# The decay loop of a gated-linear-attention stage written as a software pipeline one step deep (eight cores, Trainium2)

## The chip, the cores and the metric

One Trainium2 chip, all 8 cores, one launch. Each core computes one of eight batch entries by itself; nothing is exchanged between cores. The metric is the device time of the slowest core, in microseconds (us). Engine names are those of the profile: PE (matrix), ACT (scalar), DVE (vector), POOL (general purpose), SP (its queue issues DMAs).

## What is computed

An encoder block: RMS norm, two token mixers side by side (bidirectional chunked gated linear attention, GLA, and latent attention), one output projection, then a mixture of 32 experts, of which each token takes two. The change lies in the decay and gate part of GLA:

```python
lg_f = log_sigmoid(g_lr_f @ gla_gk_fwd_w + gla_gk_fwd_b) / 16      # and lg_b, backward in time
b = cumsum(g.reshape(B, H, n, C, DK), axis=3)                      # within chunks of C = 64
b_ref = b[:, :, :, C // 2 - 1:C // 2, :]
q_rel = qc * exp(b - b_ref)
k_rel = kc * exp(b_ref - b)
...
o_gla = rms_norm(o_gla, gla_out_gain) * silu(g_gate)
```

## The kernel before

The kernel is written engine by engine, with each instruction's waits on semaphores by hand; every engine works through its own list in order. A core goes through five stages: the input projections (`*_proj`), the gate stage (`*_gate`), attention with the GLA states woven in (`*_att`), the output projection with routing (`*_out`) and the experts (`*_exp`). Between the first two, and between attention and output, all engines meet at a barrier.

The gate stage is what the change touches. Its first half is a loop over n = 0 to 7: g = n // 2 is a block of 512 tokens, hp = n % 2 a pair of heads (128 channels). Each step handles two directions d (0 forward, 1 backward).

- PE (`pe_gate`): for even n the low-rank projection of block g into bank 0 (L672, 8 matmuls). Then the decay projection z, one float32 matmul for each d, into bank 1 + d (L678); then q into bank 3 + hp (L683) and k into bank 5 + hp (L688), 8 matmuls each.
- ACT (`act_gate`): copies the low-rank result to `lrT` (L709). Softplus in two steps for each d: Exp from the bank into `Gt[d]` (L716) and Ln in place (L719). Then, from the centred cumulative sum, `Ep` = exp(+) and `Em` = exp(-) for each d (L728, L729), and a copy of k into `kS` (L734), between the two directions.
- DVE (`dve_gate`): for each d the cumulative sum of `Gt[d]` into `Ft[d]` (L757, a scan with the mask `smask`), small copies of chunk ends and middles (L760, L762, L767), and subtractions (L763 for d = 0; L765 and L769 for d = 1). Then the two products qr = q times Ep (L774), which read q from PSUM. L778 to L783 after the loop build `alp`, the decay from chunk to chunk.
- POOL (`pool_gate`): in each step it starts two DMAs that convert expert weights to bf16 in DRAM (`w_bf`, in `stage_w`, L314) and forms the two products kr = kS times Em (L800). The conversions go on in attention (`pool_att`).

There is one `Gt` and one `Ft` for each direction, so the Exp of step n may only start when step n - 1 has read them:

```python
if n:
    e.wait_ge(s("a_e"), 4 * (n - 1) + 2 * d_ + 2)   # Ep, Em of step n - 1 are done
    e.wait_ge(s("v_d"), k - 1)                      # its last subtraction is done
```

The second half is the gate projection: 16 groups of 8 matmuls over 128 tokens each (L698), alternately into banks 7 and 6, and for each group a Silu on ACT into `hT` (L739). Group i waits for the Silu of group i - 2, and group 0 for the last `kS`. Attention's scores use banks 0 to 3, and before its first one PE waits for the last Exp, `kS` and qr. `sp_att` loads three constants (`goc` last) once the 16 Silus are done.

Of the kernel before, what the change touches and what calls it, by code (L numbers as in the profile page):

```python
# [8 lines left out]
F32 = mybir.dt.float32  # L9
# [3 lines left out]
AF = mybir.ActivationFunctionType  # L13
# [44 lines left out]
def build():  # L58
# [38 lines left out]
    with contextlib.ExitStack() as es:  # L97
# [556 lines left out]
        def sp_gate(e):  # L654
# [4 lines left out]
                        in_=bass.AP(zero_d, 0, [[0, NDUM // 128], [HW, 128], [1, HW]])).then_inc(s("d_cgla"), 16)  # L659
            e.dma_start(out=zb[:, 0:4], in_=zb_d[:, :]).then_inc(s("d_cgla"), 16)  # L660

        def pe_gate(e):
            e.wait_ge(s("d_wgla"), 32)
            e.wait_ge(s("d_cgla"), 80)
            for n in range(8):
                g, hp = divmod(n, 2)
                gs_ = slice(g * 512, (g + 1) * 512)
                if hp == 0:
                    if g:
                        e.wait_ge(s("a_lr"), g)  # L670
                    for kc in range(8):
                        ins = e.matmul(P[0][96:128, :], lhsT=wlr[:, kc, :], rhs=hT[:, kc, gs_], start=kc == 0, stop=kc == 7)  # L672
                    ins.then_inc(s("p_lr"), 1)
# [18 lines left out]
            e.wait_ge(s("a_kS"), 8)  # L692
            for i in range(NT):
                tsl = slice(i * 128, (i + 1) * 128)
                if i >= 2:
                    e.wait_ge(s("a_sg"), i - 1)
                for kc in range(8):
                    ins = e.matmul(P[7 - i % 2][:, :], lhsT=hT[:, kc, tsl], rhs=wg[:, kc, :], start=kc == 0, stop=kc == 7)  # L698
                ins.then_inc(s("p_g"), 1)

        def act_gate(e):
            e.wait_ge(s("v_yy"), 3)
            for n in range(8):
                g, hp = divmod(n, 2)
                if hp == 0:
                    e.wait_ge(s("p_lr"), g + 1)
                    if g >= 2:
                        e.wait_ge(s("p_z"), 4 * (g - 1))
                    e.activation(out=lrT[g % 2][96:128, :], in_=P[0][96:128, :], func=AF.Copy).then_inc(s("a_lr"), 1)  # L709
                for d_ in range(2):  # L710
                    k = 2 * n + d_
                    e.wait_ge(s("p_z"), k + 1)
                    if n:
                        e.wait_ge(s("a_e"), 4 * (n - 1) + 2 * d_ + 2)
                        e.wait_ge(s("v_d"), k - 1)
                    e.activation(out=Gt[d_][:, :], in_=P[1 + d_][:, :], func=AF.Exp, scale=-1.0,  # L716
                                 bias=zb[:, 4 + d_ * 2 + hp:5 + d_ * 2 + hp]).then_inc(s("a_es"), 1)
                    e.wait_ge(s("a_es"), k + 1)
                    e.activation(out=Gt[d_][:, :], in_=Gt[d_][:, :], func=AF.Ln, bias=1.0).then_inc(s("a_g2"), 1)  # L719
                for d_ in range(2):  # L720
                    k = 2 * n + d_
                    src = Gt[0] if d_ == 0 else Ft[1]
# [7 lines left out]
                    if d_ == 0:  # L730
                        e.wait_ge(s("p_gq"), 2 * n + 2)
                        if n:
                            e.wait_ge(s("g_kr"), 2 * n)
                        e.activation(out=kS[:, :], in_=P[5 + hp][:, :], func=AF.Copy).then_inc(s("a_kS"), 1)  # L734
            e.wait_ge(s("v_yy"), 7)
            e.activation(out=alp[:, :, :], in_=alp[:, :, :], func=AF.Exp, scale=-1.0 / 16).then_inc(s("a_cs"), 1)
            for i in range(NT):
                e.wait_ge(s("p_g"), i + 1)
                e.activation(out=hT[:, 0:4, i * 128:(i + 1) * 128], in_=P[7 - i % 2][:, :].rearrange("p (h n) -> p h n", h=4),  # L739
                             func=AF.Silu).then_inc(s("a_sg"), 1)  # L740

        def dve_gate(e):
            e.wait_ge(s("d_cgla"), 80)
            e.tensor_scalar(out=zb[:, 4:8], in0=zb[:, 0:4], scalar1=-1.0, scalar2=None, op0=ALU.mult).then_inc(s("v_yy"), 1)
            e.wait_ge(s("g_set"), 3)
            for n in range(8):
# [1243 lines left out]
```

## Time and profile before

| | us |
|---|---|
| median of 3 runs | 1142.21 (1135.25 to 1144.6) |
| the profiled execution, its own time | 1141.62 |
| its span, first to last instruction of its slowest core (core 2) | 1140.0 |
| spans of the 8 cores | 1098.8 to 1140.0 |
| loop of the gate stage, core 2 | 235.0 to 322.5 |
| gate projections, core 2 | 317.8 to 352.4 |

The page of the profile gives busy time for each engine, the chain of work that ended last, and groups of instructions by line. A busy share over the whole span says little, since the stages have different limits, so the gate stage is read from the timeline and from windows. The clock column is the granted clock of TensorE, 1.00 for 2.4 GHz and 0.50 for 1.2 GHz, as a mean over the window. Times of a row are microseconds from the span's start.

### The profile page before, as it was taken

To read this page: it belongs to the slowest core of one execution; us is meant where nothing else is said; L and a number is where in the kernel's file an instruction comes from. 1 tells how busy PE (TensorE), PEld (TensorE's weight loads), DVE (VectorE), ACT (ScalarE), POOL (GpSimd) and SP (SyncE) were. 2 spreads that over 40 slices of the span, in tenths; PEclk is the share of its full clock that TensorE was granted. 3 is DMA by queue.
4 is the path that set the end of the run, shared out by engine and by line. 5 is a ranking of instruction groups with operands and counts; after the bars stand their busy time and mean duration, and the time that the engine had idled before them with its cause. 6 is when DMAs were issued, how large, how long until landed. Compare 5 with 4: busy or idle time off the path is not lost.

```text
span 1140.0 us, 21320 instructions; the slowest of 8 cores (1098.8 to 1140.0 us)
## 1 busy us (share of the span) xinstructions
PE 754.8 (66%) x6718; PEld 457.1 (40%) x6770; DVE 434.9 (38%) x980; ACT 551.7 (48%) x919; POOL 377.5 (33%) x544
## 2 busy tenths in 40 slices
PE   0467765066887899999999946774075755675471
PEld 0244443022334555555555523333054643454341
DVE  1467775035630444544443403276411211121120
ACT  1477775035534898899877822343032312232130
POOL 1244455013312763333333100005642333333350
PEclk9999996568887998999988887886577878787885
DMA  9569865816522789999999668989659999999975
GB/s 156 126 119 149 139 119 93 116 27 105 100 37 41 114 109 111 116 113 158 111 123 125 82 179 252 326 266 149 77 146 245 248 247 262 252 247 251 266 137 104
DMA packets 58325, 175.05 MB, mean 154 GB/s; under 512 B 11413, under 2 KB 11925, under 8 KB 57685
## 3 DMA queue, kind: packets, MB, share of 16 engines
q0 software_dynamic: 27680, 90.89, 52.5%
q1 hardware_dynamic: 27081, 73.35, 23.5%
q10 hardware_dynamic: 3456, 9.44, 2.7%
q8 instruction: 59, 0.97, 0.4%
q14 instruction: 49, 0.40, 0.1%
HBM read 198.47 MB, written 85.71 MB: 249 GB/s over the span
## 4 chain that ended last, share of the span: by engine, by line
PE 36%; DMA 30%; issue 11%; DVE 10%; ACT 7%; POOL 3%; SPq 1%; DVEq 0%; ACTq 0%; POOLq 0%
PE pb L987 10%; DMA out<-yq,LQ 8%; DMA hs<-h_rows,LT 8%; PE pb L1003 5%; DMA X<-x 4%; ACT pbuf L1030 3%; DMA zb<-gk_b 3%; PE pb L1536 3%; DMA gcol<-g_col 3%; PE pb L698 2%; PE pb L1229 2%; DMA xt<-x 2%; POOL lists L1215 1%; DMA ent<-c_ent 1%; PE pb L678 1%
## 5 line engine op out<-in xcount | busy, mean ns | idle before, releaser
L1030 ACT ACTIVATE pbuf<-pb 128x1024 bf16<-128x1024 f32 x256 | 254.9, 1022 | 48.7 <-PE pb L987 41.2
L987 PE MATMUL pb<-qhT,khT 96*128 96x512 bf16 x512 | 165.7, 406 | 7.4 <-ACT pbuf L1030 4.2
L1003 PEld LDWEIGHTS pb<-vo,pbuf 128*128 128x128 bf16 x2048 | 102.9, 101 | 79.6 <-issue 27.1
L1585 ACT ACTIVATE xT<-pb 128x1024 bf16<-128x1024 bf16 x32 | 32.7, 1023 | 184.9 <-PE pb L1513 184.9
L1003 PE MATMUL pb<-vo,pbuf 128*128 128x65 bf16 x2048 | 111.0, 198 | 8.1 <-issue 7.5
L314 POOL DMA_DIRECT2D w_bf<-w_exp x96 | 51.8, 541 | 165.9 <-PE pb L987 113.0
L1453 POOL DMA_INDIRECT out<-yb,LT x32 | 50.9, 1590 | 159.6 <-DVE yb L1630 84.8
L1536 PE MATMUL pb<-xT,wsl 128*128 128x160 bf16 x1024 | 97.2, 258 | 0.0
L1536 PEld LDWEIGHTS pb<-xT,wsl 128*128 128x128 bf16 x1024 | 88.7, 111 | 10.9 <-issue 5.3
L1630 DVE TENSOR_SCALAR yb<-pb,LT 128x512 f32<-128x512 f32 x32 | 24.0, 751 | 141.0 <-PE pb L1547 141.0
L1229 PE MATMUL pb<-wo,hT 128*128 128x512 bf16 x248 | 65.5, 424 | 17.4 <-DVE X L1321 15.9
L1215 POOL DMA_INDIRECT lists<-ent,posA x32 | 32.0, 999 | 121.0 <-DVE posA L1421 112.2
L1287 ACT ACTIVATE hb<-X 128x1024 bf16<-128x1024 f32 x16 | 16.9, 1057 | 78.8 <-DVE X L1321 77.1
L1522 PE MATMUL pb<-ident,hq 128*128 128x128 bf16 x64 | 7.7, 295 | 71.4 <-DMA hq<-h_rows,LQ 71.4
L1513 PE MATMUL pb<-ident,hs 128*128 128x128 bf16 x256 | 25.5, 258 | 42.1 <-DMA hs<-h_rows,LT 42.1
L800 POOL TENSOR_TENSOR kr<-kS,Em 128x512 bf16<-128x512 f32 x16 | 20.1, 1267 | 95.0 <-ACT kS L734 86.5
L1229 PEld LDWEIGHTS pb<-wo,hT 128*128 128x128 bf16 x256 | 26.2, 106 | 51.2 <-issue 30.1
L1321 DVE TENSOR_TENSOR X<-X,pb 128x512 f32<-128x512 f32 x32 | 20.8, 685 | 62.3 <-DMA X<-x 30.5
L987 PEld LDWEIGHTS pb<-qhT,khT 96*128 96x128 bf16 x512 | 32.5, 99 | 29.5 <-issue 13.8
L873 POOL TENSOR_SCALAR Sb<-Tb,alp 128x128 bf16<-128x128 f32 x62 | 36.5, 600 | 16.0 <-DVE Tb L848 8.6
L1513 PEld LDWEIGHTS pb<-ident,hs 128*128 128x128 bf16 x256 | 19.9, 117 | 52.5 <-issue 52.5
L368 PE MATMUL pb<-ident,hb 128*128 128x128 bf16 x128 | 11.8, 247 | 43.6 <-DVE hb L512 43.5
(270 smaller groups left out, 1497.2 us busy)
## 6 DMA issues: line engine op xcount, KB each, us to landing
w_bf<-w_exp POOLq DMA_DIRECT2D x96, 512.0 KB, 8.7
wsl<-w_bf SPq DMA_DIRECT2D x104, 384.0 KB, 20.9
wsl<-w_bf ACTq DMA_DIRECT2D x24, 384.0 KB, 16.3
xt<-x SPq DMA_DIRECT2D x16, 512.0 KB, 7.1
X<-x SPq DMA_DIRECT2D x16, 512.0 KB, 11.9
out<-X SPq DMA_DIRECT2D x16, 512.0 KB, 8.0
h_rows<-hb SPq DMA_DIRECT2D x16, 256.0 KB, 6.2
wo<-w_out POOLq DMA_DIRECT2D x1, 2048.0 KB
```

The source lines that it names most:

```text
L314: e.dma_start(out=wbf[e_ * 128:(e_ + 1) * 128, c * 2048:(c + 1) * 2048], in_=bass.AP(wexp_d, e_ * 128 * 6144 + c * 2048, [[6144, 128], [1, ...
L873: e.tensor_scalar(out=dst, in0=Tst[hp][(k - 1) % 2][:, :], scalar1=alp[:, d_ * 2 + hp, prev:prev + 1], scalar2=None, op0=ALU.mult).then_in ...
L987: ins = e.matmul(PA[n % 2][:, kt * 512:(kt + 1) * 512], lhsT=khT[0:96, h, k * 128:(k + 1) * 128], rhs=qhT[0:96, h, qb * 512:(qb + 1) * 512 ...
L1003: ins = e.matmul(P[4 + par][:, q * 66:q * 66 + 65], lhsT=pbuf[m % 4][:, kt * 512 + q * 128:kt * 512 + (q + 1) * 128], rhs=vo[:, k, h, 0:65 ...
L1030: e.activation(out=pbuf[n % 4][:, :], in_=PA[n % 2][:, :], func=AF.Exp, scale=scale).then_inc(s("a_p"), 1)
L1215: e.indirect_dma_start(out=lst[:, :], out_offset=bass.IndirectOffsetOnAxis(ap=posA[:, k, t:t + 1], axis=0), in_=ent[:, t, k, :], in_offset ...
L1229: ins = e.matmul(P[bk][:, :], lhsT=mixT[:, kc, tsl], rhs=wo[:, kc, ch * 512:(ch + 1) * 512], start=kc == 0, stop=kc == 7)
L1453: e.indirect_dma_start(out=out_d[:, :], out_offset=bass.IndirectOffsetOnAxis(ap=LT[:, ORDER[i], 0:1], axis=0), in_=yb[:, b, :], in_offset= ...
L1513: ins = e.transpose(out=pv[:, kc, :], in_=hsB[:, i % NHS, kc * 128:(kc + 1) * 128], identity=ident[:, :])
L1536: ins = e.matmul(P[2 + m][:, f * CAP:(f + 1) * CAP], lhsT=wv[:, kc, m * 256 + f * 128:m * 256 + (f + 1) * 128], rhs=xT[:, i % 8, kc, :], s ...
L1585: e.activation(out=xT[:, i % 8, :, 0:MAIN], in_=Pb[tr_no(i) % 2][:, :].rearrange("p (c n) -> p c n", c=8), func=AF.Copy).then_inc(s("a_xT" ...
L1630: e.tensor_scalar(out=yb[:, i % NYB, 512:1024], in0=P[5][:, :], scalar1=LTg[:, ORDER[i], 1:2], scalar2=None, op0=ALU.mult).then_inc(s("v_y ...
```

## The change

The loop is turned into a pipeline: while q, k, the exponentials and the products of step n are worked on, the decay projection, softplus and scans of step n + 1 are already issued. `Gt` and `Ft` exist twice for each direction (index n % 2), so their wait reaches back two steps. PE issues z(n + 1), the next low-rank projection, then q(n) and k(n). ACT issues the softplus of n + 1 as Exp, Exp, Ln, Ln, then `lrT`, `kS(n)` and the four exponentials of n. DVE issues the scans of n + 1 ahead of the two qr of n. POOL's loop is as before. The gate projections rotate over the banks 7, 0, 6, 5 and wait for the Silu of four groups back; only group 2 waits for the last `kS`. Attention waits in addition for the Silu of group 13, the last in bank 0.

```diff
-        Gt = [A("Gt%d" % i, [128, 512], F32) for i in range(2)]
-        Ft = [A("Ft%d" % i, [128, 512], F32) for i in range(2)]
+        Gt = [[A("Gt%d_%d" % (i, d_), [128, 512], F32) for d_ in range(2)] for i in range(2)]
+        Ft = [[A("Ft%d_%d" % (i, d_), [128, 512], F32) for d_ in range(2)] for i in range(2)]
...
+        WGB = (7, 0, 6, 5)
...
+            low_rank(0)
+            decay(0)
+            for n in range(8):
+                g, hp = divmod(n, 2)
+                gs_ = slice(g * 512, (g + 1) * 512)
+                if n + 1 < 8:
+                    decay(n + 1)
+                if hp == 0 and g < 3:
+                    low_rank(g + 1)
                 if n >= 2:
                     e.wait_ge(s("v_qr"), 2 * (n - 1))
...
-                if i >= 2:
-                    e.wait_ge(s("a_sg"), i - 1)
+                if i == 1:
+                    e.wait_ge(s("a_lr"), 4)
+                if i == 2:
+                    e.wait_ge(s("a_kS"), 8)
+                if i >= 4:
+                    e.wait_ge(s("a_sg"), i - 3)
...
+            def softplus(n):
+                hp = n % 2
+                for d_ in range(2):
+                    e.wait_ge(s("p_z"), 2 * n + d_ + 1)
+                    if n >= 2:
+                        if d_ == 0:
+                            e.wait_ge(s("a_e"), 4 * (n - 2) + 2)
+                        else:
+                            e.wait_ge(s("v_d"), 2 * (n - 2) + 2)
...
+            low_rank(0)
+            softplus(0)
             for n in range(8):
                 g, hp = divmod(n, 2)
...
+                if n + 1 < 8:
+                    softplus(n + 1)
+                if hp == 0 and g < 3:
+                    low_rank(g + 1)
+                e.wait_ge(s("p_gq"), 2 * n + 2)
+                if n:
+                    e.wait_ge(s("g_kr"), 2 * n)
+                e.activation(out=kS[:, :], in_=P[5 + hp][:, :], func=AF.Copy).then_inc(s("a_kS"), 1)
...
+            scans(0)
+            for n in range(8):
+                g, hp = divmod(n, 2)
+                if n + 1 < 8:
+                    scans(n + 1)
...
+            e.wait_ge(s("a_sg"), 14)
```

On ACT, step n = 2 before: each direction's Exp and Ln, then the exponentials with `kS` between them. `Gt`, `Ft`, `Ep` and `Em` are named with the direction here.

```order
L716 ACTIVATE Gt_59_101<-pb,zb_113 128x512 [waits p_z,a_e,v_d]
L719 ACTIVATE Gt_59_101<-Gt_59_101 128x512 [waits a_es]
L716 ACTIVATE Gt_60_102<-pb,zb_113 128x512 [waits p_z,a_e,v_d]
L719 ACTIVATE Gt_60_102<-Gt_60_102 128x512 [waits a_es]
L728 ACTIVATE Ep_63_105<-Gt_59_101 128x512 [waits v_d,v_qr,g_kr]
L729 ACTIVATE Em_65_107<-Gt_59_101 128x512
L734 ACTIVATE kS_109<-pb 128x512 [waits p_gq,g_kr]
L728 ACTIVATE Ep_64_106<-Ft_62_104 128x512 [waits v_d,v_qr,g_kr]
L729 ACTIVATE Em_66_108<-Ft_62_104 128x512
```

The same place now: the softplus written is that of step 3, into the second pair of tiles, and the exponentials are those of step 2.

```order
L735 ACTIVATE Gt_0_61_103<-pb,zb_117 128x512 [waits p_z,a_e]
L735 ACTIVATE Gt_1_62_104<-pb,zb_117 128x512 [waits p_z,v_d]
L739 ACTIVATE Gt_0_61_103<-Gt_0_61_103 128x512 [waits a_es]
L739 ACTIVATE Gt_1_62_104<-Gt_1_62_104 128x512 [waits a_es]
L724 ACTIVATE lrT_76_118<-pb 32x512 [waits p_lr,p_z]
L752 ACTIVATE kS_113<-pb 128x512 [waits p_gq,g_kr]
L761 ACTIVATE Ep_67_109<-Gt_0_59_101 128x512 [waits v_d,v_qr,g_kr]
L762 ACTIVATE Em_69_111<-Gt_0_59_101 128x512
L761 ACTIVATE Ep_68_110<-Ft_1_64_106 128x512 [waits v_d,v_qr,g_kr]
L762 ACTIVATE Em_70_112<-Ft_1_64_106 128x512
```

What moved: the softplus of the next step stands ahead of `kS` and all four exponentials, and its wait for `v_d` is one of two steps back.

On DVE, step n = 1 before: both scans and what follows them, then the two qr of the same step.

```order
L757 SCALAR_TENSOR_TENSOR Ft_61_103<-smask_112,Gt_59_101 128x512 [waits a_g2,a_e]
L760 COPY end_111<-Ft_61_103 128x8 [waits v_scan]
L762 COPY mid_110<-Ft_61_103 128x8
L763 TENSOR_TENSOR Gt_59_101<-Ft_61_103 128x512
L757 SCALAR_TENSOR_TENSOR Ft_62_104<-smask_112,Gt_60_102 128x512 [waits a_g2,a_e]
L760 COPY end_111<-Ft_62_104 128x8 [waits v_scan]
L765 TENSOR_TENSOR Gt_60_102<-Ft_62_104,Gt_60_102 128x512
L767 COPY mid_110<-Gt_60_102 128x8 [waits v_scan]
L769 TENSOR_TENSOR Ft_62_104<-Gt_60_102 128x512 [waits v_end]
L774 SCALAR_TENSOR_TENSOR qr_99<-pb,Ep_63_105 128x512 [waits p_gq,a_e]
L774 SCALAR_TENSOR_TENSOR qr_99<-pb,Ep_64_106 128x512 [waits p_gq,a_e]
```

The same place now: the scans of step 2 into the first pair of tiles, then the qr of step 1.

```order
L785 SCALAR_TENSOR_TENSOR Ft_0_63_105<-smask_116,Gt_0_59_101 128x512 [waits a_g2,a_e]
L788 COPY end_115<-Ft_0_63_105 128x8 [waits v_scan]
L790 COPY mid_114<-Ft_0_63_105 128x8
L791 TENSOR_TENSOR Gt_0_59_101<-Ft_0_63_105 128x512
L785 SCALAR_TENSOR_TENSOR Ft_1_64_106<-smask_116,Gt_1_60_102 128x512 [waits a_g2,a_e]
L788 COPY end_115<-Ft_1_64_106 128x8 [waits v_scan]
L793 TENSOR_TENSOR Gt_1_60_102<-Ft_1_64_106,Gt_1_60_102 128x512
L795 COPY mid_114<-Gt_1_60_102 128x8 [waits v_scan]
L797 TENSOR_TENSOR Ft_1_64_106<-Gt_1_60_102 128x512 [waits v_end]
L807 SCALAR_TENSOR_TENSOR qr_99<-pb,Ep_67_109 128x512 [waits p_gq,a_e]
L807 SCALAR_TENSOR_TENSOR qr_99<-pb,Ep_68_110 128x512 [waits p_gq,a_e]
```

What moved: the qr stand behind the scans of the next step, so DVE has work while ACT forms the exponentials.

## Rows read from the trace of the kernel before

**Rows 1.** Windows by stage, core 2: stretch, length, busy time by engine, clock, DMA share, GB/s.

```profile
235.00:322.60 87.60, 70.56 (x203) 25.33 (x208) 54.22 (x91) 44.79 (x76) 27.10 (x30) 0.79 0.48 84
322.60:352.40 29.80, 26.60 (x114) 11.44 (x115) 0.50 (x4) 11.04 (x18) 0.00 (x0) 0.94 0.00 1
352.40:663.50 311.10, 280.30 (x3450) 172.23 (x3450) 139.20 (x350) 260.24 (x290) 123.48 (x201) 0.92 0.86 110
663.50:1140.00 476.50, 268.51 (x2182) 182.31 (x2214) 126.56 (x293) 118.04 (x193) 143.10 (x121) 0.78 0.89 218
```

**Rows 2.** Chain of waits around the gate stage: start, length, what.

```profile
199.77 35.11 DMA zb<-gk_b
235.02 3.59 PE pb L672 x8
...
239.42 3.75 PE pb L678 x4
...
353.38 5.45 DMA goc<-gla_out_gain
```

**Rows 3.** Timeline of two steps (n = 2 and 3): start, length, what, idle time before.

```profile
264.16 1.22 DVE L757 TENSOR_TENSOR_SCAN Ft<-smask,Gt 128x512 f32<-128x512 bf16 x1 [4.18 <-ACT Gt L719]
...
269.15 0.68 DVE L774 SCALAR_TENSOR_TENSOR qr<-pb,Ep 128x512 bf16<-128x512 f32 x1
...
269.35 1.98 PE L678 MATMUL pb<-lrT,waug 32*128 32x512 f32 x4
...
271.26 1.90 PE L683 MATMUL pb<-hT,wqk 128*128 128x512 bf16 x8
...
273.00 1.89 PE L688 MATMUL pb<-hT,wqk 128*128 128x512 bf16 x8
...
274.82 1.90 PE L672 MATMUL pb<-hT,wlr 128*32 128x512 bf16 x8
...
281.05 3.50 PE L678 MATMUL pb<-lrT,waug 32*128 32x512 f32 x4 [4.33 <-ACT lrT L709]
```

**Rows 4.** Windows within the gate stage, the granted clock at either level.

```profile
235.00:247.00 12.00, 10.82 (x21) 3.61 (x23) 3.87 (x8) 4.37 (x7) 0.00 (x0) 0.50 0.00 0
247.50:260.50 13.00, 8.52 (x34) 3.20 (x32) 9.07 (x15) 7.41 (x13) 5.43 (x6) 1.00 0.45 82
319.00:322.00 3.00, 3.00 (x9) 1.04 (x8) 2.67 (x5) 1.15 (x2) 0.88 (x2) 0.50 0.55 109
```

**Rows 5.** Timeline of POOL and DVE where they meet, in steps 2, 3 and 7.

```profile
268.44 0.17 DVE L767 COPY mid<-Gt 128x8 f32<-128x8 f32 x1
...
276.94 1.26 POOL L800 TENSOR_TENSOR kr<-kS,Em 128x512 bf16<-128x512 f32 x1 [3.06 <-ACT kS L734]
277.01 1.22 DVE L767 COPY mid<-Gt 128x8 f32<-128x8 f32 x1
...
321.26 1.26 POOL L800 TENSOR_TENSOR kr<-kS,Em 128x512 bf16<-128x512 f32 x1 [2.12 <-ACT Em L729]
321.31 1.30 DVE L778 TENSOR_TENSOR alp<-mid,end 128x62 f32<-128x62 f32 x1
...
322.53 0.21 DVE L779 TENSOR_TENSOR alp<-end,mid 128x62 f32<-128x62 f32 x1
```

**Rows 6.** Timeline of ACT and PE at the loop's end and in the gate projections.

```profile
324.99 1.09 ACT L739 ACTIVATE hT<-pb 128x512 bf16<-128x512 f32 x2
...
351.80 0.60 ACT L739 ACTIVATE hT<-pb 128x512 bf16<-128x512 f32 x1 [1.13 <-PE pb L698]
...
317.82 5.30 PE L698 MATMUL pb<-wg,hT 128*128 128x512 bf16 x16 [1.99 <-ACT kS L734]
325.73 1.86 PE L698 MATMUL pb<-wg,hT 128*128 128x512 bf16 x4 [2.61 <-ACT hT L739]
```

**Rows 7.** Windows at the end of attention.

```profile
640.00:650.00 10.00, 9.77 (x132) 6.22 (x131) 4.75 (x13) 9.55 (x13) 2.62 (x5) 1.00 0.64 83
650.00:660.00 10.00, 8.65 (x108) 5.27 (x108) 4.18 (x8) 9.91 (x13) 1.60 (x1) 1.00 0.01 2
```

More of the change, by code:

```diff
@@ L664, in pe_gate, with low_rank, decay @@
             e.wait_ge(s("d_cgla"), 80)
-            for n in range(8):
-                g, hp = divmod(n, 2)
[L667 to L673, printed above, removed]
+            def low_rank(g):
+                if g:
+                    e.wait_ge(s("a_lr"), g)
+                for kc in range(8):
+                    ins = e.matmul(P[0][96:128, :], lhsT=wlr[:, kc, :], rhs=hT[:, kc, g * 512:(g + 1) * 512], start=kc == 0, stop=kc == 7)
+                ins.then_inc(s("p_lr"), 1)
+            def decay(n):
+                g, hp = divmod(n, 2)
                 e.wait_ge(s("a_lr"), g + 1)
@@ L691, in pe_gate @@
             e.wait_ge(s("d_wg"), 16)
-            e.wait_ge(s("a_kS"), 8)
             for i in range(NT):
                 tsl = slice(i * 128, (i + 1) * 128)
-                if i >= 2:
-                    e.wait_ge(s("a_sg"), i - 1)
+                if i == 1:
[4 more added lines that the diff above has]
+                    e.wait_ge(s("a_sg"), i - 3)
                 for kc in range(8):
-                    ins = e.matmul(P[7 - i % 2][:, :], lhsT=hT[:, kc, tsl], rhs=wg[:, kc, :], start=kc == 0, stop=kc == 7)
+                    ins = e.matmul(P[WGB[i % 4]][:, :], lhsT=hT[:, kc, tsl], rhs=wg[:, kc, :], start=kc == 0, stop=kc == 7)
                 ins.then_inc(s("p_g"), 1)
@@ L702, in act_gate, with low_rank @@
             e.wait_ge(s("v_yy"), 3)
+            def low_rank(g):
+                e.wait_ge(s("p_lr"), g + 1)
+                if g >= 2:
+                    e.wait_ge(s("p_z"), 4 * (g - 1))
+                e.activation(out=lrT[g % 2][96:128, :], in_=P[0][96:128, :], func=AF.Copy).then_inc(s("a_lr"), 1)
+            def softplus(n):
[7 more added lines that the diff above has]
+                            e.wait_ge(s("v_d"), 2 * (n - 2) + 2)
+                    e.activation(out=Gt[n % 2][d_][:, :], in_=P[1 + d_][:, :], func=AF.Exp, scale=-1.0,
+                                 bias=zb[:, 4 + d_ * 2 + hp:5 + d_ * 2 + hp]).then_inc(s("a_es"), 1)
+                for d_ in range(2):
+                    e.wait_ge(s("a_es"), 2 * n + d_ + 1)
+                    e.activation(out=Gt[n % 2][d_][:, :], in_=Gt[n % 2][d_][:, :], func=AF.Ln, bias=1.0).then_inc(s("a_g2"), 1)
@@ L703, in act_gate @@
+            low_rank(0)
+            softplus(0)
             for n in range(8):
                 g, hp = divmod(n, 2)
[L705 to L709, printed above, removed]
+                if n + 1 < 8:
[6 more added lines that the diff above has]
+                e.activation(out=kS[:, :], in_=P[5 + hp][:, :], func=AF.Copy).then_inc(s("a_kS"), 1)
@@ L710, in act_gate @@
                 for d_ in range(2):
                     k = 2 * n + d_
[L712 to L722, printed above, removed]
+                    src = Gt[n % 2][0] if d_ == 0 else Ft[n % 2][1]
                     sgn = -1.0 if d_ == 0 else 1.0
@@ L729, in act_gate @@
                     e.activation(out=Em[d_][:, :], in_=src[:, :], func=AF.Exp, scale=-sgn / 16).then_inc(s("a_e"), 1)
[L730 to L734, printed above, removed]
             e.wait_ge(s("v_yy"), 7)
@@ L738, in act_gate @@
                 e.wait_ge(s("p_g"), i + 1)
-                e.activation(out=hT[:, 0:4, i * 128:(i + 1) * 128], in_=P[7 - i % 2][:, :].rearrange("p (h n) -> p h n", h=4),
+                e.activation(out=hT[:, 0:4, i * 128:(i + 1) * 128], in_=P[WGB[i % 4]][:, :].rearrange("p (h n) -> p h n", h=4),
                              func=AF.Silu).then_inc(s("a_sg"), 1)
@@ L745, in dve_gate, with scans @@
             e.wait_ge(s("g_set"), 3)
-            for n in range(8):
+            def scans(n):
                 g, hp = divmod(n, 2)
-                gs_ = slice(g * 512, (g + 1) * 512)
                 for d_ in range(2):
@@ L751, in dve_gate @@
                     dh = d_ * 2 + hp
-                    G, F = Gt[d_], Ft[d_]
+                    G, F = Gt[n % 2][d_], Ft[n % 2][d_]
                     Gv, Fv = c64(G[:, :]), c64(F[:, :])
                     e.wait_ge(s("a_g2"), k + 1)
-                    if n:
-                        e.wait_ge(s("a_e"), 4 * (n - 1) + 2 * d_ + 2)
+                    if n >= 2:
+                        e.wait_ge(s("a_e"), 4 * (n - 2) + 2 * d_ + 2)
                     e.tensor_tensor_scan(out=F[:, :], data0=smask[:, :], data1=G[:, :], initial=0.0, op0=ALU.mult,
@@ L769, in dve_gate @@
                         e.tensor_tensor(out=Fv, in0=Gv, in1=per_chunk(G, 32), op=ALU.subtract).then_inc(s("v_d"), 1)
+            scans(0)
[3 more added lines that the diff above has]
+                    scans(n + 1)
                 for d_ in range(2):
-                    k = 2 * n + d_
                     e.wait_ge(s("p_gq"), 2 * n + 1)
                     e.wait_ge(s("a_e"), 4 * n + 2 * d_ + 1)
-                    e.scalar_tensor_tensor(out=qr[:, d_ * 2 + hp, gs_], in0=P[3 + hp][:, :], scalar=0.125, in1=Ep[d_][:, :],
+                    e.scalar_tensor_tensor(out=qr[:, d_ * 2 + hp, g * 512:(g + 1) * 512], in0=P[3 + hp][:, :], scalar=0.125, in1=Ep[d_][:, :],
                                            op0=ALU.mult, op1=ALU.mult).then_inc(s("v_qr"), 1)
```

## The prediction

> **What bounds the kernel now.** I read first the windows by stage, since the change touches the gate stage alone [rows 1]. Its loop takes 87.6 us, and no engine is busy throughout: PE 70.6, DVE 54.2, ACT 44.8, POOL 27.1 us. The gate projections behind it take 29.8 us, of which PE is busy 26.6. The reader is to see two kinds of time: a loop in which work goes round between the engines, and a tail that PE sets.
>
> Second, the chain of waits [rows 2]. It enters the stage by a DMA that lands at 235.0, 35 us after the barrier; the change doesn't touch what is ahead of it. From there PE works through a low-rank projection (3.59 us) and the first decay pair (3.75 us). Behind the stage stands a DMA of 5.45 us, issued when the last Silu is done; it moves with it.
>
> Third, the timeline of two steps [rows 3]. From the first decay pair's scan at 264.16 through the next to 281.05, when the following block's decay begins: PE had been idle 4.33 us for `lrT`. Eight steps in 87.5 us (235.0 to 322.5) are 10.9 us for a step, the filling included. PE does nothing because the low-rank copy stands behind all exponentials on ACT, and softplus waits in one tile for them too. The scan waited 4.18 us for its Ln in turn. So the loop is a latency chain, as the change supposes.
>
> Fourth, the clock [rows 4]. PE runs at 1.2 GHz until 247, at 2.4 GHz in 247.5 to 260.5, and falls again behind idle time: after the 1.99 us ahead of 317.82 the window 319 to 322 is at 1.2 GHz [rows 4, 6].
>
> **The floor of each engine for one step.** All from rows at 2.4 GHz: PE 1.91 (decay pair, 269.35 to 271.26) + 1.74 (q, to 273.00) + 1.82 (k, to 274.82) + 0.95 (half a low-rank projection of 1.90) = 6.4 us [rows 3]. DVE: 264.16 to 269.15 is 4.99 us for both scans and their company, and two qr of 0.68 make 1.4: 6.4 us. ACT: 44.8 / 8 = 5.6 us. POOL: 27.1 / 8 = 3.4 us [rows 1]. Three engines lie within 0.8 us of each other, so a pipeline one deep can't go below 6.4 us, and what matters is what disturbs DVE and PE.
>
> **What disturbs DVE.** A copy of 8 columns takes 0.17 us at 268.44, but 1.22 us at 277.01, where POOL had begun its product at 276.94: it ends as POOL ends. The small addition at 321.31 takes 1.30 us beside POOL's product of 1.26 us, its twin at 322.53 takes 0.21 [rows 5]. So such a DVE instruction stands still for the whole POOL product, at 1.05 to 1.09 us. Before, POOL's products mostly met an idle DVE; in the new order DVE has scans(n + 1) to do just when ACT delivers `Em(n)` and POOL starts. The cost of two products for a step lies between 0 (each finds DVE at qr, which reads PSUM, or the other way round POOL waits at no cost) and 2 x 1.05 = 2.1 us. I take 2.1: the qr fill 1.4 of 6.4 us, and all else DVE does goes from SBUF to SBUF as the two disturbed instructions do.
>
> The Trainium skill, page "SBUF — State Buffer", section "Who interferes with whom", says that DVE and GpSimd share one pair of ports as an exclusive lock, that a DVE copy in a two-port mode or a DVE instruction with two SBUF inputs contends with a GpSimd instruction that reads SBUF, and that whichever issues second is blocked for the other's whole length; with at most one SBUF input and outside these modes there is no contention. The trace agrees in both instances [rows 5]; it shows none for a scan. By this rule scans, copies and subtractions all count, 8.5 us a step; by the rows alone, for copies and small additions only, it could be as little as 6.4.
>
> **The sum.** Filling: as before to 243.2 (239.42 + 3.75). Then the decay pair of step 1 at half clock, 3.75 us, to 247.0. The next low-rank projection, 3.59 at half clock or 1.90 at full: before, the clock rose at 247 behind q matmuls, here only decay matmuls stand ahead of it, so I take 3.59, to 250.5. q and k: 1.74 + 1.82, to 254.1. `kS`, one exponential, and the first qr starts at 255.4 (for the terms of about 0.6 I use the Silu's length [rows 6]). DVE's scans of step 1 are done by 253.6 and don't hold it.
>
> Steady state: 6.4 + 2.1 = 8.5 us; six steps later the qr of step 6 starts at 306.4. Draining: that qr, four exponentials of step 7, the last product of POOL: 0.7 + 2.2 + 0.2 + 1.3 = 4.4, to 310.8. Before it was 322.5 (321.26 + 1.26). The loop gives 11.7 us.
>
> Tail: from the loop's end to the first Silu 2.5 us (322.5 to 324.99: `alp`, its exponential, a table load), unchanged, so 313.3, its end 313.9. Meanwhile four groups are finished instead of two: q(7) waits for the qr of step 5, done at 299.3, k(7) ends at 302.9, and four groups at 1.73 (0.60 + 1.13 from one Silu to the next [rows 6]) at 309.8. Twelve are left, 20.7 us. PE has then been idle for 4.1 us, and I add 1.7 us, the difference of one group at 1.2 GHz, since behind the idle 2.61 ahead of 325.73 4 matmuls took 1.86. Last group 336.3, last Silu 337.0, against 352.4: the tail gives 3.7, both together 15.4 us.
>
> What lies behind it shifts as a whole. Attention is 311 us, ACT busy 260 and PE 280 of it [rows 1]; nothing in it is tied to absolute time except the weight conversions, whose DMAs fill the engines. They end at about 647, 16 us ahead of attention's end [rows 7]. Even if none of them came earlier, attention could still end at 648.1, so this cover just holds. They should come earlier too: in the loop the DMA share is 0.48 and in the tail 0.00 [rows 1]; 0.48 x 87.6 = 42 us of transfers fit in 76 us of loop.
>
> At nothing I cost: the doubled tiles (memory only); the earlier `kS` (ACT has 5.6 of 8.5 us; behind it wait the exponentials, for which DVE doesn't ask before its scans are done); attention's wait for Silu 13 (groups 14 and 15 are then still on PE for 3.4 us, the Silu is 0.6). If the cover of `kS` went, the exponentials and so qr would be later by up to its 0.6 us a step, 4 us in all.
>
> So 1141.6 - 15.4 = 1126.2 for the profiled execution; that lies 0.6 under the median, so 1126.8 for a median.
>
> **Rivals.**
> - A, the port costs little: products of POOL fall beside qr, or only the tiny copies suffer. Step 6.4 us, first qr at 253.7 with the clock up earlier, loop end about 296.1, gain 26.4 + 3.7 = 30.1: 1112. For: scans show no such length; one product of 1.26 fits beside two qr. Against: DVE would have to be free of everything else at the right moment seven times. With one product hidden, 7.4 us a step: 1120. And if the conversions didn't move, no more than 16.5 us could be had: 1126.
> - B, slower: TensorE stays at 1.2 GHz through the loop. DVE-bound steps leave PE idle 8.5 - 6.4 = 2.1 us in each, about what preceded the fall at 319. At half clock PE needs 3.75 + 2.5 x 3.59 = 12.7 us for a step; its queue from 243.2 (7 decay pairs, 3 low-rank, 16 groups: 26.2 + 10.8 + 57.4) ends at 337.6, the 16 groups of the tail follow at 1.73 each to 365.3, and the last Silu ends at 366, 13.6 us late: 1156. It decides from where over 70% of PE's work is at half clock, since 6.4 x 1.7 is the 10.9 us of now. Against: at half clock there is no idle time left, and every such stretch before ended by itself under load.
> - C, partly given back: stretches at half clock in the loop's gaps, the cover of the conversions, or attention starting in a worse phase return half of it: 1134 to 1137. For: attention loses time to such stretches today (clock 0.92 as a mean). The change not doing what it says is no great part of this: the order on ACT and DVE shows scans(n + 1) ahead of qr(n).
>
> **Chances.** Forecast, about 8.5 us a step: 0.62, with 1117 to 1133 as its own range. A 0.16, B 0.06, C 0.16. A measurement here tells about 1% from no change, 11.4 us. Faster by more than that: 0.54 of the forecast's cases and all of A, 0.70; within 1%: 0.08 + 0.16 = 0.24; slower 0.06. The range from 1109 to 1137 takes in both ends of the port's cost and most of C, and leaves out B.
>
> **What would show it.** Right: steps of 8.0 to 9.0 us between the first qr of each step; POOL's products with DVE instructions of 1.2 us or more beside them, scans among them; the last Silu 13 to 18 us earlier from the DMA that starts the stage; attention and what follows of the same length. Steps near 6.4 us would show the port's cost wrong (A); half the stage at 1.2 GHz would be B; a stage shorter by 15 and a span that isn't would be C. The forecast is wrong if the stage from 235 to the last Silu isn't shorter by at least 10 us.

## The result and the profile after

The changed kernel takes 1123.79 us as a median of 10 runs (1116.79 to 1132.66), the kernel before 1139.82 us (10 runs). The ratio is 0.9855, with a 95% interval of 0.9821 to 0.989: 16 us less, where 15.4 were forecast. Ratios here leave out executions in which one die was longer at a lower clock, or whose time was over 1.5% above the fastest of the same kernel; by that e5 below keeps too few for a ratio, e6 keeps three of its seven executions and e10 two of seven.

The slowest core of the profiled execution is now core 7 (span 1116.3 us). Before it was core 2, so core 2 comes first, where the rows of before are from. Windows by stage, core 2 of the kernel after, cut at the end of DVE's last qr, at the last Silu and behind attention (columns as in [rows 1]):

```profile
235.30:309.10 73.80, 66.23 (x216) 24.81 (x217) 58.85 (x90) 42.22 (x76) 28.25 (x29) 0.85 0.65 76
309.10:335.00 25.90, 23.21 (x107) 10.17 (x105) 1.72 (x4) 10.80 (x18) 1.29 (x2) 1.00 0.46 71
335.00:646.50 311.50, 279.13 (x3454) 172.10 (x3454) 140.54 (x352) 260.58 (x290) 123.51 (x201) 0.93 0.86 110
646.50:1111.90 465.40, 269.97 (x2210) 179.75 (x2210) 125.41 (x291) 117.95 (x193) 143.09 (x121) 0.79 0.90 224
```

The first cut lies 1.3 us ahead of the end of POOL's last product, which closed the loop in [rows 1]:

```profile
307.89 2.50 POOL L833 TENSOR_TENSOR kr<-kS,Em 128x512 bf16<-128x512 f32 x2 [4.49 <-ACT Em L762]
```

Cut there as before, the loop shrank from 87.5 (235.02 to 322.52) to 75.1 us (235.30 to 310.39), and what is between it and the last Silu from 29.9 to 24.6. Busy times of ACT (44.8 to 42.2) and DVE (54.2 to 58.9) are nearly the old ones: the same work lies closer together, and DVE has grown by what it is held up. Attention takes 309.1 us from the last Silu to the last exponential, against 310.4.

From the last exponential to the last instruction core 2 takes 467.8 us instead of 477.2, and that isn't the change's doing. Core 2 processes an overflow tile at the end of the experts stage (`hq` by `fent`) both before and now, and no other core does. As a mean over the eight cores of the two profiled executions that part is 456.4 us before and 457.2 after, and attention 312.5 and 313.4. The stage is 17.6 us shorter as a mean, it starts 1.3 us later, and a core's whole span is 14.6 us shorter (1116.6 to 1102.0): the gain was made in the gate stage and most of it passed on. The other 3 us are less than what one core differs from the next.

The chain of waits, core 2, answers to [rows 2]. The same DMA starts the stage, at 235.30 instead of 235.02, and the DMA behind it is as long as it was:

```profile
198.47 36.69 DMA zb<-gk_b
235.30 3.58 PE pb L672 x8
239.70 7.16 PE pb L681 x8
...
336.01 5.47 DMA goc<-gla_out_gain
```

The timeline of one step on the slowest core (core 7) shows what sets its length; DVE first, then POOL and PE:

```profile
281.05 1.28 DVE L807 SCALAR_TENSOR_TENSOR qr<-pb,Ep 128x512 bf16<-128x512 f32 x2
282.25 1.22 DVE L785 TENSOR_TENSOR_SCAN Ft<-smask,Gt 128x512 f32<-128x512 bf16 x1
283.56 0.99 DVE L788 COPY end<-Ft 128x8 f32<-128x8 f32 x1
284.47 0.16 DVE L790 COPY mid<-Ft 128x8 f32<-128x8 f32 x1
284.55 1.77 DVE L791 TENSOR_TENSOR Gt<-Ft 128x512 f32<-128x512 f32 x1
286.24 1.21 DVE L785 TENSOR_TENSOR_SCAN Ft<-smask,Gt 128x512 f32<-128x512 bf16 x1
287.55 0.17 DVE L788 COPY end<-Ft 128x8 f32<-128x8 f32 x1
287.63 0.69 DVE L793 TENSOR_TENSOR Gt<-Ft,Gt 128x512 f32<-128x512 f32 x1
288.43 0.17 DVE L795 COPY mid<-Gt 128x8 f32<-128x8 f32 x1
288.53 0.69 DVE L797 TENSOR_TENSOR Ft<-Gt 128x512 f32<-128x512 f32 x1
289.14 1.28 DVE L807 SCALAR_TENSOR_TENSOR qr<-pb,Ep 128x512 bf16<-128x512 f32 x2
...
283.17 2.59 POOL L833 TENSOR_TENSOR kr<-kS,Em 128x512 bf16<-128x512 f32 x2 [4.50 <-ACT Em L762]
...
290.56 2.83 PE L696 MATMUL pb<-hT,wqk 128*128 128x512 bf16 x8 [2.57 <-DVE qr L807]
```

From one pair of qr (281.05) to the next (289.14) are 8.1 us. The steps before it took 9.96, 7.85 and 8.08 us, those behind it 8.28 and 8.07. DVE has no idle time in it: each row starts as the one before ends. But the `end` copy takes 0.99 us where [rows 5] have 0.17 for such a copy, and the first subtraction 1.77 us where the second takes 0.69. Both stand beside POOL's two products, 2.59 us from 283.17. PE waits for DVE's qr, 2.57 us ahead of 290.56; it is no longer the one that is waited for, as in [rows 3]. A scan meets a product too, two steps earlier, and there it is POOL that waits: two products take 3.89 us instead of 2.5.

```profile
268.39 1.22 DVE L785 TENSOR_TENSOR_SCAN Ft<-smask,Gt 128x512 f32<-128x512 bf16 x1
...
268.53 3.89 POOL L833 TENSOR_TENSOR kr<-kS,Em 128x512 bf16<-128x512 f32 x2 [2.96 <-ACT Em L762]
```

The first of these steps is longer for another reason, here on core 2: DVE waits 1.56 us for ACT, whose softplus of step 2 stands behind the four exponentials of step 0.

```profile
255.44 0.69 DVE L807 SCALAR_TENSOR_TENSOR qr<-pb,Ep 128x512 bf16<-128x512 f32 x1 [0.53 <-ACT Ep L761]
...
258.72 1.22 DVE L785 TENSOR_TENSOR_SCAN Ft<-smask,Gt 128x512 f32<-128x512 bf16 x1 [1.56 <-ACT Gt L739]
...
265.39 1.27 DVE L807 SCALAR_TENSOR_TENSOR qr<-pb,Ep 128x512 bf16<-128x512 f32 x2
```

The clock (windows, core 7) stays at 2.4 GHz for 40 us of loop, across one gap of PE of 1.2 us, and falls to 1.2 GHz after the gap of 2.57 us and again after one of 2.98, for 3.4 us each. Before, on core 2, it was at 1.2 GHz for 6.8 us in every second step, from about 261, 282 and 302, of which [rows 4] show none.

```profile
250.50:291.00 40.50, 36.74 (x139) 14.32 (x138) 36.49 (x56) 27.36 (x51) 19.95 (x20) 1.00 0.77 91
292.00:294.50 2.50, 2.50 (x8) 0.85 (x7) 2.50 (x3) 2.50 (x5) 2.50 (x3) 0.50 1.07 123
302.00:334.00 32.00, 29.52 (x138) 13.26 (x137) 7.73 (x14) 13.01 (x22) 3.62 (x5) 1.00 0.63 78
```

The loop's end and the tail, core 7, ACT first, then PE, answer to [rows 6]: four groups are ready when the first Silu comes, PE had idled 2.48 us, and from 313.19 on the twelve others run at 2.4 GHz without a gap (96 matmuls in 20.88 us).

```profile
312.45 2.06 ACT L767 ACTIVATE hT<-pb 128x512 bf16<-128x512 f32 x4
...
334.17 0.60 ACT L767 ACTIVATE hT<-pb 128x512 bf16<-128x512 f32 x1 [1.13 <-PE pb L714]
...
303.64 7.07 PE L714 MATMUL pb<-wg,hT 128*128 128x512 bf16 x32
313.19 20.88 PE L714 MATMUL pb<-wg,hT 128*128 128x512 bf16 x96 [2.48 <-ACT hT L767]
```

The weight conversions moved forward with everything else: on core 2 their DMAs end near 628 us and attention's last exponential at 644.1 (before, near 647 and at 662.8) [rows 7].

```profile
620.00:630.00 10.00, 8.32 (x110) 5.16 (x110) 3.07 (x6) 8.09 (x9) 0.00 (x0) 0.98 0.75 95
630.00:640.00 10.00, 8.73 (x97) 5.41 (x96) 4.18 (x8) 8.45 (x11) 1.60 (x1) 0.85 0.01 2
```

### The profile page after: what moved, and what is told of

It reads as the page before. It is cut to its first block, busy times and chain, and to the rows that moved or that the text cites. A ratio compares the mean times of both kernels' runs of the same rounds, so it can differ in the third digit from the quotient of the medians.

```text
span 1116.3 us, 21102 instructions; the slowest of 8 cores (1083.4 to 1116.3 us)
## 1 busy us (share of the span) xinstructions
PE 751.7 (67%) x6726; PEld 452.4 (41%) x6726; DVE 431.7 (39%) x940; ACT 548.0 (49%) x917; POOL 373.7 (33%) x538
## 4 chain that ended last, share of the span: by engine, by line
PE 34%; DMA 26%; DVE 11%; issue 11%; ACT 7%; SPq 5%; another core or an unknown queue 2%; POOL 2%; DVEq 1%; ACTq 0%; POOLq 0%
PE pb L1021 10%; DMA hs<-h_rows,LT 6%; DMA out<-yq,LQ 5%; PE pb L1037 5%; SPq L1210 4%; ACT pbuf L1064 3%; DMA zb<-gk_b 3%; DMA gcol<-g_col 3%; DMA X<-x 2%; PE pb L1263 2%; PE pb L714 2%; PE pb L1570 2%; DMA wsl<-w_bf 2%; DMA hq<-h_rows,LQ 1%
## 5 line engine op out<-in xcount | busy, mean ns | idle before, releaser
L1021 PE MATMUL pb<-qhT,khT 96*128 96x512 bf16 x512 | 170.4, 417 | 6.7 <-ACT pbuf L1064 4.4
L1037 PEld LDWEIGHTS pb<-vo,pbuf 128*128 128x128 bf16 x2048 | 106.0, 103 | 82.5 <-issue 32.0
L1037 PE MATMUL pb<-vo,pbuf 128*128 128x65 bf16 x2048 | 114.1, 201 | 9.2 <-issue 8.4
L1570 PE MATMUL pb<-xT,wsl 128*128 128x160 bf16 x1024 | 94.7, 254 | 7.4 <-DMA wsl<-w_bf 7.1
L1570 PEld LDWEIGHTS pb<-xT,wsl 128*128 128x128 bf16 x1024 | 85.9, 108 | 17.4 <-issue 11.4
L1263 PE MATMUL pb<-wo,hT 128*128 128x512 bf16 x256 | 68.9, 431 | 15.3 <-DVE X L1355 14.5
L1321 ACT ACTIVATE hb<-X 128x1024 bf16<-128x1024 f32 x16 | 16.9, 1057 | 78.3 <-DVE X L1355 73.5
L833 POOL TENSOR_TENSOR kr<-kS,Em 128x512 bf16<-128x512 f32 x16 | 22.5, 1423 | 78.3 <-ACT Em L762 78.3
L368 PE MATMUL pb<-ident,hb 128*128 128x128 bf16 x128 | 12.3, 252 | 43.5 <-DVE hb L512 43.5
```

The lines of the kernel that those rows point to most:

```text
L1021: ins = e.matmul(PA[n % 2][:, kt * 512:(kt + 1) * 512], lhsT=khT[0:96, h, k * 128:(k + 1) * 128], rhs=qhT[0:96, h, qb * 512:(qb + 1) * 512 ...
L1037: ins = e.matmul(P[4 + par][:, q * 66:q * 66 + 65], lhsT=pbuf[m % 4][:, kt * 512 + q * 128:kt * 512 + (q + 1) * 128], rhs=vo[:, k, h, 0:65 ...
L1263: ins = e.matmul(P[bk][:, :], lhsT=mixT[:, kc, tsl], rhs=wo[:, kc, ch * 512:(ch + 1) * 512], start=kc == 0, stop=kc == 7)
L1570: ins = e.matmul(P[2 + m][:, f * CAP:(f + 1) * CAP], lhsT=wv[:, kc, m * 256 + f * 128:m * 256 + (f + 1) * 128], rhs=xT[:, i % 8, kc, :], s ...
```

## The experiments

Each kernel is read by its stage: from the first low-rank matmul of the gate stage to the end of its last Silu, taken from the timeline of each core and given as a mean over the cores. It scatters by 1 to 2 us from core to core, the time of a whole run by 10 or more, so the stage decides and the time confirms. Before: 116.6 (115.2 to 117.5). After: 99.1 (97.9 to 100.0). The first Silu comes 89.3 us after the start before, 76.8 after.

My theory: the pipeline makes DVE the limit of a step, and its floor of 6.4 us isn't reached because DVE and POOL hold each other up whenever POOL reads SBUF. The rival: no such holding; DVE is full, or ACT's chain over `kS` sets the step.

**e1, POOL reads nothing.**

```diff
-                    e.tensor_tensor(out=kr[...], in0=kS[:, :], in1=Em[d_][:, :], op=ALU.mult).then_inc(s("g_kr"), 1)
+                    e.wait_ge(s("g_scr"), 2 * n + d_)
+                    e.memset(scr[:, :], 0.0).then_inc(s("g_scr"), 1)
+                    e.memset(kr[...], 0.0).then_inc(s("g_kr"), 1)
```

> The changed kernel, but POOL's two products kr = kS x Em of each step are replaced by two memsets each (128x512 bf16, one into a spare tile, one into kr): POOL reads nothing there, and the values of kr (so the GLA result) are left out. Theory (DVE is held while POOL reads SBUF): DVE's subtractions of 1.77 us go back to 0.69, the step falls from 8.1 to 8.3 us to 6.4 to 6.9 us, the first Silu comes at 62 to 67 us behind the stage's first matmul instead of 75.6 to 77.5, the stage takes 85 to 90 instead of 98 to 100 us, and the time is about 12 us under the changed kernel's, near 1112. Rival (DVE's long instructions come from something else, such as ACT and PE being busier): step, stage and time as in the changed kernel, 1124.

Stage 87.5 us, first Silu at 64.0 to 66.2, time 1111.38 us, ratio 0.9727 (0.9668 to 0.9787). The timeline of DVE, with a pair of memsets of POOL behind it:

```profile
275.78 1.28 DVE L808 SCALAR_TENSOR_TENSOR qr<-pb,Ep 128x512 bf16<-128x512 f32 x2
...
278.45 0.69 DVE L792 TENSOR_TENSOR Gt<-Ft 128x512 f32<-128x512 f32 x1
...
281.25 0.62 DVE L796 COPY mid<-Gt 128x8 f32<-128x8 f32 x1
281.35 0.69 DVE L798 TENSOR_TENSOR Ft<-Gt 128x512 f32<-128x512 f32 x1
281.96 1.28 DVE L808 SCALAR_TENSOR_TENSOR qr<-pb,Ep 128x512 bf16<-128x512 f32 x2
...
280.86 0.52 POOL L835 MEMSET scr<- 128x512 bf16 x1 [4.30 <-ACT Em L763]
281.32 0.52 POOL L836 MEMSET kr<- 128x512 bf16 x1
```

The subtractions are at 0.69 us again, and DVE's step is 6.2 us (275.78 to 281.96). Every second step is 6.6 us, since DVE then waits 0.3 to 0.4 us for ACT. Of the rows of this step only the copy `mid` is still longer, 0.62 us, and it costs nothing: the next subtraction starts 0.10 us behind its start, as ever. This fits the Trainium skill, page "SBUF — State Buffer", section "Who interferes with whom": a GpSimd instruction that only writes doesn't contend with a DVE instruction for its second input, but does with a copy in a two-port mode. The theory holds. But two memsets take 1.0 us, less than a product's 1.26, so by itself this run doesn't exclude the rival's chain over POOL and `kS`. The time is less sure than the stage here and in e8: with the GLA result left out the tokens are routed otherwise, and the overflow tile falls to core 3.

**e7, POOL reads twice as long.** The product is formed once into a spare tile and once into `kr`; ACT waits for both before it overwrites `kS` or `Em`.

```diff
+                    e.wait_ge(s("g_scr"), 2 * n + d_)
+                    e.tensor_tensor(out=scr[:, :], in0=kS[:, :], in1=Em[d_][:, :], op=ALU.mult).then_inc(s("g_scr"), 1)
                     e.tensor_tensor(out=kr[...], in0=kS[:, :], in1=Em[d_][:, :], op=ALU.mult).then_inc(s("g_kr"), 1)
```

> The changed kernel with each of POOL's products formed twice, once into a spare tile and once into kr, so POOL reads SBUF for 4 x 1.26 us a step instead of 2 x 1.26. Theory (DVE is held as long as POOL reads): the step grows by up to 2 x 1.05 = 2.1 us to 10.2 us, less where a product now falls beside the qr (1.2 us of a step): 9.2 to 10.4; stage 107 to 116 us, time near 1136. Rival (no holding; ACT's chain over kS only): POOL's 5.0 + 1.1 us fit in a step of 8.2, stage 98 to 102, time 1124 to 1127.

Stage 111.2 us, 12.1 more than in the changed kernel; ratio 0.996 (0.9891 to 1.0029), so the gain in time is gone or nearly, and of the 17.6 us in the stage two thirds are. The step is 8.9 us (qr at 297.32 and 306.26; the first two steps take 11.0 and 10.1), a little under the range I gave. In these rows the two engines hold each other by turns. POOL, then DVE:

```profile
289.54 1.26 POOL L838 TENSOR_TENSOR kr<-kS,Em 128x512 bf16<-128x512 f32 x1
...
292.79 2.24 POOL L837 TENSOR_TENSOR scr<-kS,Em 128x512 bf16<-128x512 f32 x1 [0.98 <-ACT Em L765]
294.99 1.78 POOL L838 TENSOR_TENSOR kr<-kS,Em 128x512 bf16<-128x512 f32 x1
...
289.57 2.31 DVE L788 TENSOR_TENSOR_SCAN Ft<-smask,Gt 128x512 f32<-128x512 bf16 x1
...
297.32 1.27 DVE L810 SCALAR_TENSOR_TENSOR qr<-pb,Ep 128x512 bf16<-128x512 f32 x2
...
306.26 1.28 DVE L810 SCALAR_TENSOR_TENSOR qr<-pb,Ep 128x512 bf16<-128x512 f32 x2
```

A scan that starts 0.03 us after a product takes 2.31 instead of 1.22 us: it is held as the copies are. And POOL's products of 1.26 us take 1.78 and 2.24. The rival, by which all this fits in 8.2 us, is out.

**e4, the products on DVE.** DVE reads k from PSUM, as it does q; `kS` and its copy on ACT go.

```diff
+                    e.wait_ge(s("p_gq"), 2 * n + 2)
+                    e.wait_ge(s("a_e"), 4 * n + 2 * d_ + 2)
+                    e.tensor_tensor(out=kr[...], in0=P[5 + hp][:, :], in1=Em[d_][:, :],
+                                    op=ALU.mult).then_inc(s("g_kr"), 1)
```

> The changed kernel with the two products kr moved from POOL to DVE, reading k from PSUM (so the copy kS is gone from ACT, and PE's k of step n waits for the products of step n - 2); POOL only starts its two weight copies a step. Theory (POOL's reading costs DVE 2.1 us a step): DVE's step is 4.99 + 4 x 0.64 = 7.6 us with nothing held, against 8.1 to 8.3 now; seven steps and a shorter drain (0.7 instead of 2.5 us for the last product) give 4 to 6 us: stage 93 to 96 us, time near 1119. Rival (POOL's products cost DVE nothing, DVE is simply full): two more instructions of 0.64 us lengthen the step to 9.4 us, stage 106 to 108 us, time near 1132.

DVE has two more instructions in each step, and its step is shorter: 7.4 us, first scan to first scan.

```profile
272.57 1.22 DVE L781 TENSOR_TENSOR_SCAN Ft<-smask,Gt 128x512 f32<-128x512 bf16 x1
...
277.55 0.68 DVE L803 SCALAR_TENSOR_TENSOR qr<-pb,Ep 128x512 bf16<-128x512 f32 x1
278.15 0.68 DVE L807 TENSOR_TENSOR kr<-pb,Em 128x512 bf16<-128x512 f32 x1
...
279.94 1.22 DVE L781 TENSOR_TENSOR_SCAN Ft<-smask,Gt 128x512 f32<-128x512 bf16 x1
```

Stage 93.7 us, 5.3 less than in the changed kernel. Against a DVE that is full and not held this is the plainest evidence, since more work on the limiting engine could only have lengthened its step. Against the rival's other half, ACT's chain over `kS`, it says nothing, as e4 takes `kS` away too; there e7 speaks, and the row of qr behind row in the changed kernel, where DVE doesn't wait for ACT. The time doesn't settle it: 1123.76 us, ratio 0.9836 (0.9769 to 0.9904), 2 us under the changed kernel's ratio with an interval of 8 us to each side.

**e2 and e3, each half of the change alone.** e2 has the new loop and the old two banks with the wait for the last `kS` ahead of group 0; e3 the old loop and the four banks.

```diff
 # e2, against the changed kernel
-                if i == 1:
-                    e.wait_ge(s("a_lr"), 4)
-                if i == 2:
+                if i == 0:
                     e.wait_ge(s("a_kS"), 8)
-                if i >= 4:
-                    e.wait_ge(s("a_sg"), i - 3)
+                if i >= 2:
+                    e.wait_ge(s("a_sg"), i - 1)
```

> Only the loop's pipeline with the doubled tiles; the gate projections as before (two banks, the first group behind the last kS). Theory (loop and tail give their parts separately): the first Silu as in the changed kernel, 75.6 to 77.5 us behind the stage's start, but 14 groups left behind it instead of 12, so a stage of 101 to 104 us and a time of about 1127. Rival (the tail is bound by ACT or the four banks were not needed): stage 98 to 100 us, 1124.

> Only the four banks of the gate projections; the loop as before. Theory: the first Silu as before at 87.7 to 90.0 us behind the stage's start, four groups done by then instead of two, so a stage of 112 to 114 us instead of 115 to 117.5, and a time 3 to 4 us under the kernel before, about 1136. Rival (what the chain loses ahead of the first Silu it regains): no difference, 1140.

e2: stage 104.4 us (I had expected 101 to 104), first Silu at 75.3 to 77.8, ratio 0.9877 (0.9806 to 0.9948), which overlaps with the changed kernel's. e3: stage 112.4 us, first Silu at 87.7 to 90.0, ratio 0.9982 (0.9947 to 1.0016), so its 4.3 us in the stage can't be told from nothing in the time. PE at the start of the tail, e2, then e3:

```profile
303.11 3.61 PE L712 MATMUL pb<-wg,hT 128*128 128x512 bf16 x16 [0.89 <-ACT kS L750]
311.52 27.10 PE L712 MATMUL pb<-wg,hT 128*128 128x512 bf16 x112 [4.80 <-ACT hT L765]
```

```profile
315.40 7.07 PE L703 MATMUL pb<-wg,hT 128*128 128x512 bf16 x32
325.48 9.80 PE L703 MATMUL pb<-wg,hT 128*128 128x512 bf16 x37 [3.01 <-ACT hT L744]
```

So the loop gives 12.3 us of the stage and the banks 4.3 alone, 5.3 on top of the loop. With two banks PE stands 4.80 us; with four it does 32 matmuls ahead of the gap and has 96 left.

**e8, the kernel before without POOL's reading.** The same memsets in the old loop.

> The kernel before with POOL's products replaced by memsets as in the run e1 (the values of kr, so the GLA result, are left out). Theory (the holding cost the kernel before only the four copies and one addition that met a product, 5.3 us): first Silu 5 to 6 us earlier, at 82 to 84.5 us, stage 109 to 112 us instead of 115 to 117.5, time near 1134. So the holding costs the pipeline, with 12 us, more than twice what it cost the loop before. Rival (it cost the loop before just as much): stage 103 to 106 us, time near 1128.

Stage 109.2 us, but with a wide spread (105.5 to 112.5), first Silu at 79.7 to 86.8; ratio 0.9913 (0.9852 to 0.9975). The mean is in the range, the account behind it is not: I had added up the five held instructions to 5.3 us, and 7.5 us went. The cores differ in PE's stretches at 1.2 GHz: 3.4, 6.8, 3.4 and 3.4 us on core 0 (stage 105.5), 6.8, 10.2 and 10.3 on core 4 (112.5). So shorter waits may also have spared half clock, which I argue from these two cores and no run shows. The holding cost the loop before 7.5 us and costs the pipeline 11.6: more, but not over twice as much, as I had expected.

**e5, e6, e9, e10: a version that goes further.** On top of e4, the first six groups go to banks 7, 0, 1, 2, 6, 5, so that only the fifth waits for the last product (in e4 PE stood 1.61 us for it ahead of the third); then 7, 6, 5 in turn. e5 and e9 are the changed kernel again, e10 is e6 again.

```diff
-        WGB = (7, 0, 6, 5)
+        WGB = (7, 0, 1, 2, 6, 5) + (7, 6, 5) * 3 + (7,)
...
+                if i == 2:
+                    e.wait_ge(s("a_es"), 16)
+                if i == 4:
+                    e.wait_ge(s("g_kr"), 16)
```

> The changed kernel as it is, on the same chip as the three kernels beside it, so that their times can be set against it. Expected: 1124 (1119 to 1129), stage 98 to 100 us. Theory and rival agree here.

> Products kr on DVE as in the run e4, and the gate projections' first six groups in banks 7, 0, 1, 2, 6, 5, so that only the fifth waits for the last product; then banks 7, 6, 5 in turn. Theory: in e4 PE stood 1.6 us ahead of the third group for the last product, and this goes: stage 91 to 93 us against 92 to 96, time 6 to 8 us under the changed kernel of the same call, near 1117. Rival (what the stage gains in e4 is given back in attention, since the e4 runs came out at the changed kernel's time): stage 91 to 93 us, time 1124, and attention from the last Silu to its last exponential longer by 6 us or more than in the changed kernel.

> The changed kernel once more, beside e10, since on the chip of the run e5 hardly an undisturbed execution of it was had. Expected: a ratio to the kernel before of 0.985 (0.980 to 0.990). Theory and rival agree here.

> The kernel of e6 once more, on one chip with the changed kernel. Theory (a stage shorter by 7 us than the changed kernel's passes on to the end): ratio to the kernel before 0.976 to 0.982, and 5 to 9 us under e9. Rival (what the stage gains beyond the change is given back in attention): ratio as e9's within 0.003, and attention longer by 6 us or more in the profile.

e5: stage 99.0 us, median 1141.93 us, far above the 1119 to 1129 that I had expected, but beside 1153.75 of the kernel before on that chip. e6: stage 91.4 us (six cores, with a mean granted clock of 0.90 to 0.93 in it; the other two had 0.74 and took 106), ratio 0.9663 (0.9595 to 0.9732). e9: stage 99.3 us, ratio 0.9828 (0.9755 to 0.99). e10: stage 90.9 us, ratio 0.9702 (0.9604 to 0.9801). PE in e6 goes from the last k into the gate projections without a gap (core 0):

```profile
296.62 2.73 PE L701 MATMUL pb<-hT,wqk 128*128 128x512 bf16 x8
299.18 23.04 PE L718 MATMUL pb<-wg,hT 128*128 128x512 bf16 x106
```

The stage is 8 us shorter than the changed kernel's in both runs. e6 has its whole interval below the changed kernel's 0.9821 to 0.989. e9 and e10 on one chip differ by 1.3%, but their intervals overlap, and in e6 the time fell by more than the stage explains (1.9% are 22 us). But those ratios rest on three and two executions. Over all executions on that chip the medians are 1136.53 us for e10 and 1134.50 for e9, so the 5 to 9 us that I had expected under e9 are missing in the time. The time goes by core 2, which has the overflow tile: it is the slowest core in all seven executions of e10, at 1131.5 us as a mean of its spans against 1133.1 in e9, while the other seven cores have 1103.1 against 1116.1. So the version beats the kernel before, most of its cores beat the changed kernel's, and whether its time does stays open.

Attention from last Silu to last exponential was no longer than in the changed kernel beside it (means of 314.4 in e10, 319.2 us in e9), so the rival, that it is given back there, has nothing for it. Behind attention core 2 took 495.5 us in the profiled execution of e10 and 479.4 in that of e9; why is not shown.

## Why the prediction was right, and where it missed

1. The loop is a latency chain and becomes limited by DVE: right, from its second step on. The first qr was forecast at 255.4 and started at 255.4 on core 2; the low-rank projection at half clock (3.59 forecast, 3.53 measured) was the right choice.
2. The step of 8.5 us: the mechanism is shown by e1, e4 and e7, but two sizes were off and nearly cancelled, which is luck. From the first qr to the one six steps later 51.0 us were forecast and 50.3 measured on core 2. The first step took 9.95 us, outside the 8.0 to 9.0 that the prediction named as its sign: "steady state" was reckoned from the first qr, though DVE still had to wait 1.9 us for ACT there (0.34 and 1.56). The other five took 8.07 as a mean. So the term of holding, 2.1 us, was too large: in e1 the same five steps take 6.35 us, which leaves 1.7 (in the step shown above the held rows add 0.82 and 1.08, 1.9 us on 6.2). A product may also find a scan running and wait itself, at no cost to DVE.
3. That scans are held like copies was left to the rule of the Trainium skill that the prediction cites, as the trace before showed no case. e7 shows one: 2.31 us.
4. Loop and tail: the loop was forecast to end at 310.8 and ended at 310.4 on core 2. The first Silu was forecast 78.3 us after the start and came at 77.4; from there to the last Silu's end 23.7 forecast, 22.3 measured. Here a step of the prediction failed: "I add 1.7 us, the difference of one group at 1.2 GHz". PE's idle time was 2.46 us on core 2 (2.48 on core 7), not 4.1, since the four groups ended at 311.0 and not at 309.8, and the twelve groups ran at 2.4 GHz.
5. What lies behind moves as a whole: right for attention (309.1 against 310.4 us on core 2, 313.4 against 312.5 as a mean) and the conversions, whose cover of 16 us moved along.
6. The sum, 15.4 us forecast, came out at 17.7 us in the stage on core 2 (17.6 as a mean) and 16 in the time. Rival A would have needed a step near 6.4 us, rival B a loop at 1.2 GHz; on core 7 it was at 1.2 GHz for 3.4 us twice. Rival C is not excluded for a microsecond or two: what lies behind the stage was 1.7 us longer as a mean of the cores, which one execution of each kernel doesn't resolve.

## What to carry to other kernels

When a pipeline removes the idle time of an engine, the engines beside it stop missing one another: reckon the new step with what they hold each other up, not with the sum of old busy times. Here this took 1.7 of the 4.5 us a step that the floors promised. Where DVE is the limit and POOL's work reads SBUF, it can pay to give that work to DVE from PSUM, even though DVE gets longer. And measure a stage from its own rows: the time of eight cores hid 4 us that every core's stage showed.

## What the runs showed of the hardware that was not expected

The holding goes both ways: POOL's product took 2.14 us at the longest in the changed kernel beside a scan, and 2.24 in e7, instead of 1.26. Memsets of POOL lengthened only the rows of DVE's copies (0.17 to 0.62 us), without delaying what followed, and no subtraction.

The length of a gap alone doesn't tell whether PE's clock falls. In the changed kernel a gap of 1.20 us on core 7 left it at 2.4 GHz, and so did one of 2.48; one of 2.57 was followed by 3.4 us at 1.2 GHz, and so was one of 1.21 on core 1, where eight matmuls then took 3.33 instead of 1.89 us:

```profile
275.37 3.33 PE L696 MATMUL pb<-hT,wqk 128*128 128x512 bf16 x8 [1.21 <-DVE qr L807]
```

It can also fall while PE is busy: on core 7 it was at 2.4 GHz from 240.2 to 243.6 and then at 1.2 GHz until 250.4, in the midst of the decay matmuls.
